# The second half of an expert's output is copied out of PSUM by ScalarE instead of VectorE

## What was changed

ScalarE's step gets a second copy behind the one of half 0: it waits for the bank of half 1 and writes the second half of `Y`. The wait for the store of two experts ago is already made ahead of the first copy. VectorE's step loses its copy of half 1 with its three waits.

```diff
@@ -1050,6 +1050,8 @@
                 if not isinstance(it, int) or it > 0:
                     act.wait_ge(Y_out[par], it * 16)
                 act.activation(Y[par][:, 0:HALF], b[:], copy).then_inc(free_of(("Y", par, 0)), 1)
+                b = wait_full(act, ("Y", "last" if last else par, 1), it=it)
+                act.activation(Y[par][:, HALF:], b[:], copy).then_inc(free_of(("Y", par, 1)), 1)
 
             act_step(0, 0)
             act_step(1, 0)
@@ -1467,11 +1469,6 @@
                     c += 2
                 lo_part(c + 4, it)
                 lo_part(c + 5, it)
-                b = wait_full(dve, ("Y", "last" if last else par, 1), it=it)
-                wait_read(dve, ("Y", par, 0), it=it)
-                if not isinstance(it, int) or it > 0:
-                    dve.wait_ge(Y_out[par], it * 16)
-                dve.tensor_copy(Y[par][:, HALF:], b[:]).then_inc(free_of(("Y", par, 1)), 1)
 
             dve_step(0, 0)
             dve_step(1, 0)
```

## The program it belongs to

```python
def hierarchical_moe(h, w_group, b_group, w_expert, b_expert, w_gate, w_up, w_down):
    ...  # top-1 group, top-2 experts in it; weights in `combine`
    y = jnp.zeros_like(ht)
    for e in range(N_EXPERTS):
        he = jax.nn.silu(ht @ w_gate[e]) * (ht @ w_up[e])
        y = y + combine[:, e:e + 1] * (he @ w_down[e])
    return y.reshape(B, S, D)
```

## Where the time went without the edit

| what | before |
|---|---|
| median of three runs | 795.45 us |
| profiled execution, its own time | 796.13 us |
| profiled execution, span | 794.4 us |
| busy share of the span: TensorE, VectorE, ScalarE | 93%, 67%, 53% |
| wlo split (L1144, VectorE), 127 times | 2.30 us each |
| whi split (L846, ScalarE), 127 times | 1.92 us each |
| copy of Y half 0 (L1052, ScalarE), 16 times | 0.60 us each, the last starts at 713.4 us |
| copy of Y half 1 (L1474, VectorE), 16 times | 0.68 us each, the last starts at 715.5 us |
| waits of TensorE from 440 us on for `he` (L1458) | once, 2.2 us |

### Profiler output for the unedited kernel

How to read it: one execution, slowest core, us unless ns; L and a number is a source line. 1 busy time by engine, 2 the same in 40 slices (tenths; PEclk the granted TensorE clock), 3 DMA queues, 4 the chain that set the end, 5 groups by cost and what they waited for, 6 DMA issues and landing times.

```text
span 794.4 us, 9525 instructions
## 1 busy us (share of the span) xinstructions
PE 736.0 (93%) x3403; PEld 603.9 (76%) x3403; DVE 531.8 (67%) x600; ACT 418.9 (53%) x447; POOL 71.1 (9%) x88
## 2 busy tenths in 40 slices
PE   4999999999999999999928999999999999987894
PEld 3887877888877788888516888888888888866783
DVE  4859484444234542754673999999999999965635
ACT  6382733333234434211414777778887787753713
POOL 2040400000000004000111000000100000003101
PEclk9999988999979999999957999999999999999998
DMA  8731314132312229240574899999999999977002
GB/s 255 240 107 53 112 50 144 58 103 67 107 66 81 93 79 318 86 153 0 223 285 146 299 420 410 414 421 416 415 404 413 417 417 410 381 277 266 15 1 106
DMA packets 55880, 173.30 MB, mean 218 GB/s; under 512 B 6792, under 2 KB 25768, under 8 KB 43432
## 3 DMA queue, kind: packets, MB, share of 16 engines
q1 hardware_dynamic: 46040, 146.13, 47.9%
q10 hardware_dynamic: 6352, 14.16, 4.9%
q0 software_dynamic: 3456, 12.58, 4.5%
HBM read 156.08 MB, written 16.78 MB: 218 GB/s over the span
## 4 chain that ended last, share of the span: by engine, by line
PE 82%; DVE 8%; ACT 3%; DMA 3%; issue 3%; POOL 1%; SPq 0%; POOLq 0%; DVEq 0%; ACTq 0%
PE bank L1560 24%; PE bank L1562 24%; PE bank L1561 24%; PE bank L1759 2%; PE bank L1660 2%; DMA raw<-in_w_in_dram 1%; PE bank L1658 1%; PE bank L1671 1%; PE bank L1793 1%; ACT whi L846 1%; PE bank L1657 1%; PE bank L1725 1%; DMA yg<-expert_out_scratch,slot_i 1%; PE bank L1661 1%; DVE h L1331 1%
## 5 line engine op out<-in xcount | busy, mean ns | idle before, releaser
L1144 DVE TENSOR_TENSOR wlo<-raw,whi 128x2048 fp32r<-128x2048 f32 x127 | 290.4, 2297 | 81.2 <-ACT whi L846 72.1
L846 ACT ACTIVATE whi<-raw 128x2048 fp32r<-128x2048 f32 x127 | 243.8, 1921 | 92.2 <-PE bank L1562 88.3
L1560 PE MATMUL bank<-hT_hi,whi 128*128 128x512 f32 x256 | 106.1, 414 | 4.4 <-DVE hT_lo L1171 4.4
L1560 PE MATMUL bank<-whi,XT_hi 128*128 128x512 f32 x256 | 103.6, 405 | 1.5 <-DVE XT_lo L1441 1.5
L1562 PE MATMUL bank<-hT_hi,wlo 128*128 128x512 f32 x256 | 104.1, 407 | 0.0
L1561 PE MATMUL bank<-hT_lo,whi 128*128 128x512 f32 x256 | 103.7, 405 | 0.0
L1562 PE MATMUL bank<-whi,XT_lo 128*128 128x512 f32 x256 | 100.8, 394 | 0.0
L1561 PE MATMUL bank<-wlo,XT_hi 128*128 128x512 f32 x256 | 100.5, 393 | 0.0
L1560 PEld LDWEIGHTS bank<-hT_hi,whi 128*128 128x128 f32 x256 | 51.0, 199 | 16.4 <-issue 5.3
L1561 PEld LDWEIGHTS bank<-hT_lo,whi 128*128 128x128 f32 x256 | 51.0, 199 | 10.6
L1562 PEld LDWEIGHTS bank<-hT_hi,wlo 128*128 128x128 f32 x256 | 50.3, 197 | 11.2
(11 more groups left out here) (256 smaller groups left out, 1222.1 us busy)
## 6 DMA issues: line engine op xcount, KB each, us to landing
raw<-in_w_exp_gate_dram SPq DMA_DIRECT2D x32, 1024.0 KB, 10.3
raw<-in_w_exp_up_dram SPq DMA_DIRECT2D x32, 1024.0 KB, 8.8
raw<-in_w_exp_down_dram SPq DMA_DIRECT2D x32, 1024.0 KB, 9.6
raw<-in_w_in_dram SPq DMA_DIRECT2D x18, 1024.0 KB, 5.4
expert_out_scratch<-Y SPq DMA_DIRECT2D x16, 512.0 KB, 5.5
gates_scratch<-stage ACTq DMA_DIRECT2D x16, 256.0 KB, 2.0
raw<-in_w_out_dram SPq DMA_DIRECT2D x4, 1024.0 KB, 5.7
raw<-in_w_ple_gate_dram SPq DMA_DIRECT2D x4, 1024.0 KB, 11.2
```

The source lines that it names most:

```text
L846: act.activation(whi[c % SPLIT_SLOTS][:], raw[raw_slot[c]][:], copy).then_inc(hi_ready, 1)
L1144: dve.tensor_tensor(wlo[c % SPLIT_SLOTS][:], raw[raw_slot[c]][:], whi[c % SPLIT_SLOTS][:].bitcast(F32), ALU.subtract).then_inc(lo_ready, 1)
L1560: pe.matmul(dst, lhs[0], rhs[0], start=first, stop=False)
```

## Timing with the edit

Run time stayed within half a per cent, up by 0.38%.

The changed kernel takes 798.97 us (median of six runs, 798.13 to 800.21) against 795.46 us for the kernel before (six runs, 794.52 to 797.61). The ratio is 1.0038 with a 95% interval of 1.0022 to 1.0054: it is slower by 3.5 us, half of the 7 us forecast.

The account below looks back on a forecast made before the run. The prediction took TensorE to set the time in the expert stage. From 795.45 us it added 7.9 for 14 boundaries and 0.25 for the last expert, less 1.2 at the end: 802.4 us, range 798.8 to 805.0.

Parts of the forecast that it names:

- The path, ScalarE's copy to TensorE: Boundary between experts: second copy ahead of silu makes silu and all behind it 0.6 to 0.67 us later, so TensorE stalls.
- VectorE's relief buys nothing: Expert boundary: VectorE gives up 0.68 us, but where it then waits for ScalarE's hi parts, so nothing is gained.
- 14 x 0.56 = 7.9 us: Expert loop: TensorE stalls about 0.65 and 0.48 us in turn on 14 boundaries, 7.9 us in all.
- The delay: Expert boundary: he comes late by 0.67 us in one phase and 0.61 in the other, from the 0.60 us copy.
- The slack: Room before TensorE loads he: none where he ends at 545.77 us, some 0.1 to 0.15 us where at 598.91.
- the strongest way to the other side: TensorE's queue absorbs the 0.6 us, only the end's gain remains: 794.2 us; no own chance, faster overall 0.06.
- Part of it shows as a wait for the first gate wlo: Expert boundary: part of TensorE's 7.9 us loss appears as a wait for the first gate wlo; no size for the part.
- The `he` transposes: Expert boundary: TensorE's load of he comes late, stalling it about 0.65 and 0.48 us in turn.
- The last expert, "+0.25": Last expert, where TensorE already waits: the change adds about 0.25 us.
- The end, "-1.2 us": After the last expert: store and gathers start 1.6 us earlier, ScalarE's later pT_hi takes back a few tenths: -1.2 us.

## Looking back

### Why the prediction was right on the way and wrong on the size

The forecast was 802.4 us (798.8 to 805.0), slower by 7 us. Measured were 798.97 us against 795.46, slower by 3.5. The kernel got slower because ScalarE's added copy delays the hi and then the lo part of the next expert's gate weights, and TensorE waits for them at each of 14 boundaries between experts: one expert takes 18.06 us instead of 17.75. Step by step:

- **The path, ScalarE's copy to TensorE: right.** ScalarE's copy of the second half stands ahead of silu, the XT_hi evictions and the hi part of the next gate chunk. VectorE can make that chunk's lo part only after the hi part, and TensorE needs the lo part for its next product. With ScalarE's copy added and VectorE's kept, a step of one expert took 18.06 us, just as in the changed kernel, against 17.75 before. That is 14 x 0.30 = 4.2 us, more than the 3.5 us measured for the whole change.
- **"VectorE's relief buys nothing": right.** With VectorE's copy cut to 8 columns and nothing else changed, a step stayed at 17.75 us. VectorE only waited longer for ScalarE.
- **"14 x 0.56 = 7.9 us": wrong, and this is the step that failed.** Measured were 14 x 0.30 = 4.2 us. It was a delay less a slack, and both were mis-sized. There are two kinds of boundary, in turn.
  - The delay was put at 0.61 and 0.67 us, the copy's whole duration and more. Counted from ScalarE's first copy, the hi part of the gate chunk began 2.02 us later before and 2.54 after at the boundary near 590 us, and 2.23 before and 2.62 after at the one near 537 us. The delay was 0.52 and about 0.40 us. Instructions on ScalarE overlap: a 0.60 us copy lets silu start after 0.49 us. Near 590 us silu itself came 0.60 us later, but the XT_hi evictions, 0.55 us behind silu before, now stand 0.48 behind it. Near 537 us the 0.17 us for which ScalarE sat idle ahead of silu is gone with the copy there. Even by durations the forecast's own figures gave only 0.49 us there: bank full at 537.14, copy of 0.60, silu before at 537.25.
  - The slack was put at nothing near 537 us and at 0.1 to 0.15 us in the other kind, read from when the load of `he` *did* start. Lost were 0.30 us of delays of 0.40 and 0.52, so the slack was 0.10 and 0.22 us. Room lies between a load and its product. The transposes of `he` started 0.23 us after their load before and 0.11 us after it now, so a load that came later cost its product less. The forecast had named this as the strongest way to the other side, as TensorE taking up all of the 0.6 us; it took up a part.
- **"Part of it shows as a wait for the first gate wlo": nearly all of it does.** Of the 0.30 us, 0.26 lie there: the product that needs it advances the chain by 0.47 us instead of 0.23, after 0.02 us of issue. The `he` transposes, which the forecast put in the centre, lose nothing of their own.
- **The last expert, "+0.25": it cost 0.44 us** (8.75 against 8.31 us from the 15th expert's first copy of Y to the last `he` transposes). The forecast gave no working for it. VectorE's first split there came 0.68 us later, counted from that copy (702.49 - 698.88 against 699.19 - 696.26). Its two splits then took 4.49 us instead of 4.72, as the second no longer stood waiting for its hi part.
- **The end, "-1.2 us": borne out by the medians, but not clear of noise.** With the change made for the last expert alone the median fell from 796.12 to 794.89 us (ratio 0.9985, 0.9971 to 1.0). In the traces of the kernels before and after, the end gained 0.66 us (89.83 to 89.17).

The ledger: 4.26 for the 14 boundaries, 0.44 for the last expert and -0.66 for the end give 4.04 us from the traces; with -1.2 for the end they give 3.5 us. The interval of the measured ratio is 1.75 to 4.3 us.

These are the rows from which the delay and the room are counted. Before, ScalarE at the boundary near 590 us, and ScalarE and the `he` transposes at the one near 537 us (their load is at 545.82):

```profile
589.82 0.60 ACT L1052 ACTIVATE Y<-bank 128x512 f32<-128x512 f32 x1 [0.20 <-PE bank L1562]
590.32 0.60 ACT L1034 ACTIVATE sil<-bank 128x512 f32<-128x512 f32 x1
590.87 1.09 ACT L1023 ACTIVATE XT_hi<-bank 128x512 fp32r<-128x512 f32 x2
591.84 1.92 ACT L846 ACTIVATE whi<-raw 128x2048 fp32r<-128x2048 f32 x1
```

```profile
536.48 0.60 ACT L1052 ACTIVATE Y<-bank 128x512 f32<-128x512 f32 x1
...
538.71 1.93 ACT L846 ACTIVATE whi<-raw 128x2048 fp32r<-128x2048 f32 x1
...
546.05 0.63 PE L1793 MATMUL bank<-ident,he 128*128 128x128 f32 x4
```

The first copy starts at 589.82 and lasts 0.60, yet silu starts at 590.32. The overlap of 0.1 us was there to be read before the change, and a forecast from starts would have had it. After the change, near 537 us, the copy, the hi part, the load of `he` and its transposes start at 536.34, 538.96, 546.08 and 546.19 us. Near 590 us ScalarE shows:

```profile
590.62 0.60 ACT L1052 ACTIVATE Y<-bank 128x512 f32<-128x512 f32 x1 [0.20 <-PE bank L1559]
591.23 0.60 ACT L1054 ACTIVATE Y<-bank 128x512 f32<-128x512 f32 x1
591.72 0.59 ACT L1034 ACTIVATE sil<-bank 128x512 f32<-128x512 f32 x1
592.20 1.09 ACT L1023 ACTIVATE XT_hi<-bank 128x512 fp32r<-128x512 f32 x2
593.16 3.74 ACT L846 ACTIVATE whi<-raw 128x2048 fp32r<-128x2048 f32 x2
```

In this case's rows the overlap is 0.60 - 0.49 = 0.11 us. The Trainium skill, page "ScalarE: Activation LUTs", section "What ACT_TABLE_LOAD costs", says that back-to-back ACTIVATEs overlap by about 93 ns; the 0.10 to 0.12 us here lie just above that.

That a load has room of its own is also seen at the first gate product: its load came 0.38 us late and the product advanced the chain by only 0.24 us more. The Trainium skill, page "TensorE: Matmul & The Clock Gate", section "Step-by-step: what each phase is for", says that TensorE pulls weight loads ahead of products in flight when the row groups don't conflict or the load goes to the background weight buffer. The trace agrees as far as its loads of 0.19 us run during products of 0.39 us; the size of the room, 0.10 and 0.22 us, comes from the runs.

What made ScalarE's 0.17 us of idle time vanish stays open. In the instruction list a branch of the loop stands between the copy and silu in the steps that had it, and no run separates the two.

### What to carry to other kernels

Moving work from a busy engine to a less busy one costs time when the receiving engine starts the chain that the bounding engine waits for next. Compare where each engine waits at the boundary: here VectorE waited for ScalarE, so VectorE's time was free and ScalarE's was not.

Price an added instruction by the distance between starts of such instructions in the trace (0.49 us here), not by its duration (0.60 us). The slack of an engine whose weight loads run ahead of its products can be more than the gap in the rows (0.10 and 0.22 us here, against a reading of none and 0.1 to 0.15). A run with the added work doubled shows it: 0.30 us were lost of the first dose, 0.50 of the second.

A change made in a loop and at its end should be counted apart: here the loop lost 4.2 us, while moving the last expert's copy alone changed the median by -1.2 us, with an interval that reaches no gain.

### What the runs showed of the hardware

After the waits for `he` and heT_lo in the last expert (2.2 and 1.5 us before), TensorE's granted clock falls from 1.00 to the lower level, 1.2 GHz, and the length of that stretch differs. Around the last `he` transposes and the down product the windows give, before:

```profile
704.60:713.90 9.30, 7.82 (x28) 6.26 (x29) 3.56 (x3) 4.91 (x4) 0.00 (x0) 0.82 1.03 376
```

and in the kernel changed for the last expert alone, with the same waits of 2.2 and 1.5 us ahead of it:

```profile
704.00:714.50 10.50, 9.02 (x28) 7.10 (x29) 3.81 (x3) 4.64 (x4) 0.00 (x0) 0.67 1.03 372
```

From the start of the last `he` transposes to the start of ScalarE's first copy of that output it took 8.85 us before (704.57 to 713.42) and 10.20 us here (703.97 to 714.17), though no instruction ahead of them differs between the two kernels. In the chain, 6 products advance by 0.43 us before they return to 0.23 us in the one, and 12 in the other. After the full change the clock of that stretch was also 0.67 (707.6 to 717.8 us). So what a single trace shows of the end, -0.66 us, has an uncertainty of the size of the effect, and the timed runs are the better measure of it.

In the loop the granted clock was 1.00, before and after, and there a trace is sharp: the three kernels in which ScalarE has no second copy in the loop (before, VectorE's copy cut to 8 columns, the last expert alone) all took 17.75 us a step.
